# Softmax attention stage: the transposed weights copied out by two engines, and the values issued one unit later

## The edit

For each unit, ScalarE now copies only the transposed weights of head 0 (512 columns), and VectorE those of head 1, with a semaphore `e_td` of its own; on VectorE the copy of unit n-1 stands between the row maxima of unit n+1 and the reciprocal of unit n. On TensorE, values(q), which consumes the units 2q and 2q+1, is issued behind the transposes of unit 2q+2 and no longer behind those of unit 2q+1; the last one follows the loop.

```diff
@@ def turn(n):
                 if n:
                     p.wait_ge(e_tc, n)
+                    p.wait_ge(e_td, n)
                 else:
                     p.wait_ge(r_ln, 3)
@@ def values(q):
                 p.wait_ge(e_tc, 2 * q + 2)
+                p.wait_ge(e_td, 2 * q + 2)
@@ att_pe, the loop
                 turn(n)
                 if n == 1:
                     rope_rot_pe(p, 2)
-                if n % 2 == 1:
-                    values(n // 2)
+                if n % 2 == 0 and n:
+                    values(n // 2 - 1)
+            values(AN // 2 - 1)
@@ att_act, copy_t
-                a.activation(APT[n // 2 % 2][:, :, (n % 2) * P:(n % 2 + 1) * P],
-                             aux[:, 0:2, :].rearrange("p j (s t) -> p (j s) t", t=P), ACT.Copy).then_inc(e_tc, 1)
+                a.activation(APT[n // 2 % 2][:, 0:TB, (n % 2) * P:(n % 2 + 1) * P],
+                             aux[:, 0, :].rearrange("p (s t) -> p s t", t=P), ACT.Copy).then_inc(e_tc, 1)
@@ att_dve
+            def copy_t(n):
+                v.wait_ge(turned, n + 1)
+                if n == 0:
+                    v.wait_ge(z_hi, 12)
+                if n % 2 == 0 and n >= 4:
+                    v.wait_ge(valued, n // 2 - 1)
+                v.tensor_copy(APT[n // 2 % 2][:, TB:2 * TB, (n % 2) * P:(n % 2 + 1) * P],
+                              aux[:, 1, :].rearrange("p (s t) -> p s t", t=P)).then_inc(e_td, 1)
+
             row_max(0)
             for n in range(AN):
                 if n + 1 < AN:
                     row_max(n + 1)
+                if n:
+                    copy_t(n - 1)
                 v.wait_ge(e_p, 2 * n + 2)
@@ att_dve, after the loop
+            copy_t(AN - 1)
             out_lo(ATT_H // 2 - 1)
```

More of the change, by code:

```diff
@@ L1393, in build @@
         scored, e_max, e_p, e_rc, e_pn = sem("scored"), sem("e_max"), sem("e_p"), sem("e_rc"), sem("e_pn")
-        turned, e_tc, valued = sem("turned"), sem("e_tc"), sem("valued")
+        turned, e_tc, e_td, valued = sem("turned"), sem("e_tc"), sem("e_td"), sem("valued")
         A_MAX, A_SUM, A_RC = small[:, 0:32], small[:, 32:64], small[:, 64:96]
```

## The computation

```python
def block(q_blk):
    s = jnp.einsum('bkgqd,bksd->bkgqs', q_blk, kt).astype(jnp.float32) * scale
    p = jax.nn.softmax(s, axis=-1).astype(vt.dtype)
    return jnp.einsum('bkgqs,bksd->bkgqd', p, vt)
```

## The kernel as it stood

| what | value |
|---|---|
| measured time, median of 3 | 2050.46 us (2050.22 to 2051.16) |
| the profiled execution: its own time / its span | 2049.9 / 2048.1 us |
| TensorE busy | 1936.8 us (95%) |
| VectorE busy | 961.6 us (47%) |
| ScalarE busy | 729.8 us (36%) |
| attention, from 905 us to the start of `att_out` at 975.3 us | 70.3 us |

### Its profile

One profiled execution on the slowest core, in us unless ns is written; L12 is line 12 of the kernel. 1 busy time (PEld: TensorE's weight loads), 2 busy tenths in 40 slices (PEclk: granted clock), 3 DMA queues, 4 the chain that ended last, 5 costly groups with the idle time before them and its releaser, 6 DMA issues.

```text
span 2048.1 us, 24698 instructions
## 1 busy us (share of the span) xinstructions
PE 1936.8 (95%) x9394; PEld 1575.1 (77%) x9394; DVE 961.6 (47%) x1290; ACT 729.8 (36%) x855; POOL 775.6 (38%) x225
## 2 busy tenths in 40 slices
PE   5999999989999999777999999999898999999999
PEld 4878778778788877644778888887787787888887
DVE  5244533676505644855576326628958262111111
ACT  5244424343323334236432222233246342222221
POOL 3222314433344334210334444343475433434343
PEclk9999999999999999899999999999999999999999
DMA  4211112445345524100445346422221232223322
GB/s 166 86 62 62 62 62 72 175 139 192 122 153 185 186 84 146 42 21 1 165 161 188 105 172 203 147 91 72 103 81 46 82 103 82 78 92 108 102 77 98
DMA packets 45933, 223.90 MB, mean 109 GB/s; under 512 B 4880, under 2 KB 9104, under 8 KB 31008
## 3 DMA queue, kind: packets, MB, share of 16 engines
q1 hardware_dynamic: 45424, 221.00, 31.7%
q10 hardware_dynamic: 432, 1.84, 0.2%
HBM read 220.68 MB, written 2.13 MB: 109 GB/s over the span
## 4 chain that ended last, share of the span: by engine, by line
issue 55%; PE 26%; POOL 13%; DVE 5%; ACT 1%; DMA 0%; POOLq 0%; SPq 0%; DVEq 0%; ACTq 0%
PE pairs L461 13%; POOL wl L2061 12%; PE pairs L485 5%; PE pairs L476 2%; PE pairs L778 2%; PE pairs L785 1%; DVE arena L1955 1%; DVE arena L1939 1%; PE pairs L504 1%; DVE arena L401 1%; ACT wh L427 0%; PE aux L843 0%; PE aux L831 0%; DVE arena L1948 0%; DMA raw<-in_w 0%
## 5 line engine op out<-in xcount | busy, mean ns | idle before, releaser
L2061 POOL TENSOR_TENSOR wl<-raw,wh 128x2048 fp32r<-128x2048 f32 (+2 forms) x173 | 714.7, 4132 | 1253.0 <-ACT wh L427 1253.0
L461 PE MATMUL pairs<-xh,wh 128*128 128x512 f32 x1176 | 465.9, 396 | 36.1 <-POOL wl L2061 22.5
L461 PE MATMUL pairs<-xh,wl 128*128 128x512 f32 x1176 | 462.6, 393 | 0.0
L461 PE MATMUL pairs<-xl,wh 128*128 128x512 f32 x1176 | 462.4, 393 | 0.0
L427 ACT ACTIVATE wh<-raw 128x2048 fp32r<-128x2048 f32 x173 | 329.9, 1908 | 270.1 <-PE pairs L485 165.2
L461 PEld LDWEIGHTS pairs<-xh,wh 128*128 128x128 f32 x1176 | 224.0, 190 | 87.7 <-issue 17.9
L461 PEld LDWEIGHTS pairs<-xh,wl 128*128 128x128 f32 x1176 | 224.0, 190 | 47.5 <-issue 1.0
L461 PEld LDWEIGHTS pairs<-xl,wh 128*128 128x128 f32 x1176 | 223.7, 190 | 47.2
L485 PE MATMUL pairs<-zh,wh 128*128 128x512 f32 x518 | 204.3, 394 | 7.0 <-POOL wl L2061 7.0
L485 PE MATMUL pairs<-zh,wl 128*128 128x512 f32 x518 | 202.9, 392 | 0.0
L485 PE MATMUL pairs<-zl,wh 128*128 128x512 f32 x518 | 202.7, 391 | 0.0
(11 more groups left out here) (308 smaller groups left out, 2995.6 us busy)
## 6 DMA issues: line engine op xcount, KB each, us to landing
raw<-in_w SPq DMA_DIRECT2D x115, 1024.0 KB, 5.0
arena<-in_ada SPq DMA_DIRECT2D x96, 512.0 KB, 4.4
raw<-in_w SPq DMA_DIRECT2D x48, 704.0 KB, 4.1
raw<-in_w SPq DMA_DIRECT2D x10, 512.0 KB, 3.6
arena<-mx_rows SPq DMA_DIRECT2D x16, 256.0 KB, 3.5
h<-in_xT SPq DMA_DIRECT2D x4, 512.0 KB, 8.4
outT<-h SPq DMA_DIRECT2D x8, 256.0 KB, 4.6
arena<-in_pool ACTq DMA_DIRECT2D x1, 1024.0 KB, 8.2
```

The costliest lines, as they stand in the source:

```text
L461: mm = p.matmul(pairs[:, 2 * slot + m, :], w[:, slot, at:at + P], src[part][:, k, :], start=(k == 0 and w is wh and part == 0), stop=(k == ...
L2061: g.tensor_tensor(wl[:, slot, 0:w], raw[:, slot, 0:w], wh[:, slot, 0:w].bitcast(F), ALU.subtract).then_inc(lo_done, 1)
```

## Timing with the edit

The kernel needs nearly the same time, 0.16% less.

| | before | after |
|---|---|---|
| median of 20 executions | 2051.15 us (2049.10 to 2052.83) | 2047.76 us (2046.19 to 2049.29) |
| ratio to before, 95% interval | | 0.9984 (0.9977 to 0.9990) |
| the profiled execution: its time / its span | 2049.9 / 2048.1 us | 2048.02 / 2046.2 us |
| first transposes to the start of `att_out`, profiled | 68.89 us | 67.28 us |

The change is faster by 0.16%, some 3.4 us. The attention stage of the profiled executions became 1.6 us shorter. Executions of one kernel differ by three to six microseconds, and the profiled ones differ in code that nobody touched too: the first transposes begin at 906.39 us before and at 907.75 us after.

What follows compares the result with a forecast made beforehand. No engine was full; a closed chain of 7.5 us a pair bounded the attention stage. Some 3 us won, less 1.2 at the start and 0.5 at the end, net 1 to 2, gave 2048.6 us, range 2045.6 to 2050.9.

Steps and rivals of the forecast that it cites:

- The chain: Attention stage, pair of units: ScalarE's 1.1 us copy leaves the closed loop, VectorE's 0.65 enters; 7.5 us becomes 7.1.
- The forecast of 7.1 us for a pair: Attention loop through the even unit: 1.1 + 1.9 + 1.2 + 1.15 + 0.65 + 1.1 = 7.1 us.
- the forecast gains of 0.4 and 0.8: Attention pairs gain about 0.4 us, about 0.8 where a drain held up ScalarE's copy; five pairs give some 3 us.
- The price of VectorE's copy: Attention stage, VectorE between maxima and scaling: one added half copy, 512 PSUM columns, estimated at 0.65 us.
- The start: Start of the attention stage, with the rotary work: two added copies on VectorE's chain cost about 1.2 us.
- way to the other side: Attention: VectorE copy about 1 us, half clock for some first values, no loop gain, about 2055 us; slower chance 0.06.
- The end: End of the attention stage: last but one pair's values cost about 0.5 us; a held clock gives up to 1.6.
- The sum: Whole attention stage: some 3 us won, less about 1.2 and 0.5, for a net gain of 1 to 2 us.

## Looking back

### Why the prediction was right, and which terms were off

**What made the kernel faster is the place of the values, not the split of the copy.** With the values alone moved behind the following unit's transposes the kernel took 2044.42 us against 2050.99 before (ratio 0.9975, 0.9964 to 0.9985); with the copy alone split between ScalarE and VectorE it took 2057.91 us (ratio 1.0034, 1.0022 to 1.0046; most of that loss is at the start, where the first values then wait for VectorE). Both together took 2047.76 us against 2051.15 (ratio 0.9984, 0.9977 to 0.9990). The split takes back part of what the order gains: a pair of units took 6.35 us without it and 6.95 with it. That rests on the profiled stage, as the intervals of the two times overlap.

- **The chain: right.** The prediction said that the change takes the 1.1 us of ScalarE's copy out of the closed chain through a pair of units and puts VectorE's copy, estimated at 0.65 us, in. TensorE's wait of 1.11 us ahead of the values is gone. The new copy took 0.68 us, and without it (values moved only) a pair took 6.35 us against 6.95, so its price in the chain is 0.60. The forecast of 7.1 us for a pair was 0.15 too long. The four pairs from the fifth unit to the twelfth took 27.78 us in place of 30.82; by the forecast gains of 0.4 and 0.8 they would have won 2.4 us, and they won 3.04.
- **The price of VectorE's copy.** The page "VectorE: DVE Perf Modes" of the Trainium skill, in the section "Why PSUM operands drop a tier", says that an operand in PSUM holds a float32 instruction to VectorE's basic rate. The trace agrees: the copy of 512 columns out of PSUM took 0.68 us, and the two scalings of 512 columns in SBUF together 0.88.
- **The start: mis-sized.** The prediction charged 1.2 us for two VectorE copies beside the rotary work (the position embedding of the later heads, done between the first units), and nothing for the new place of the values (the lower clock stood only in its way to the other side); from the first transposes to those of the fifth unit the change lost 2.58 us (25.81 against 23.23), although 16 matmuls of values have left that stretch. With only the values moved it took 24.83 us: the place of the values cost 1.60 us, and the split of the copy 0.98 more. So the charge for the copies was about right, and the missing term is the place of the values. Before, the first values ran in the wait for the rotary work:

```profile
918.84 1.95 PE L1524 MATMUL aux<-arena 128*64 128x256 f32 x16 [1.41 <-DVE arena L1455]
...
922.20 1.09 PE L1512 MATMUL aux<-cst,arena 128*128 128x128 f32 x8 [0.35 <-DVE arena L1635]
```

  After, TensorE had a gap of 4.31 us ahead of the third transposes:

```profile
919.07 1.13 PE L1499 MATMUL pairs<-arena 64*128 64x512 f32 x4
...
924.51 1.97 PE L1513 MATMUL aux<-cst,arena 128*128 128x128 f32 x8 [4.31 <-DVE arena L1649]
...
926.40 3.18 PE L1526 MATMUL aux<-arena 128*64 128x256 f32 x16
...
930.58 1.09 PE L1513 MATMUL aux<-cst,arena 128*128 128x128 f32 x8
```
```profile
916.00:924.50 8.50, 4.20 (x9) 1.12 (x7) 5.19 (x8) 2.04 (x5) 0.00 (x0) 0.70 0.00 0
924.50:930.60 6.10, 6.09 (x29) 3.52 (x29) 2.73 (x5) 1.94 (x5) 0.00 (x0) 0.64 0.01 3
```

  This is the timeline after, and the stretches around the end of the gap with the granted clock (0.70 and 0.64) as the third number from the end. Eight transposes took 1.97 us in place of 1.09, sixteen values 3.18 in place of 1.95: they ran for the most part at the lower of the clock's two levels, 1.2 GHz and not 2.4. The Trainium skill, page "TensorE: Matmul & The Clock Gate", section "What's actually happening", tells of a gate that sets the rate by how busy TensorE has just been; the trace agrees, with 1.97 us behind the wait of 4.31 us and 1.09 us behind the one of 0.35. With the first values put back into the gap, and the copy ahead of them moved to where VectorE waits anyway, the third transposes ran in 1.09 us, the first values in 1.95, and the start took 22.01 us. By these times 2.1 of the 3.8 us won there are the clock (0.88 for the transposes, 1.23 for the values), an estimate.
- **The end: right, with its condition.** The prediction charged 0.5 us for the values of the last but one pair standing in the end, and offered up to 1.6 back if the clock held for the last values. It held: the last values took 1.95 us and not 3.60, and from the thirteenth unit's transposes to `att_out` it took 13.69 us in place of 14.84, 1.15 less. The last values before, and after:

```profile
971.74 3.60 PE L1524 MATMUL aux<-arena 128*64 128x256 f32 x16 [1.11 <-ACT arena L1571]
```
```profile
973.15 1.95 PE L1526 MATMUL aux<-arena 128*64 128x256 f32 x16 [0.88 <-DVE arena L1636]
```

  With the values of the last but one pair put back to their old place the last ones took 3.29 us, and the end was 2.24 us longer than in the changed kernel (one execution).
- **The sum.** The prediction expected 1 to 2 us net, and the stage of the profiled executions gave 1.6 (67.28 against 68.89). That this agrees is in part luck: with the clock held at the end the prediction's own terms give 2.9 us (3, less 1.2 and 0.5, plus 1.6), and the 1.4 us more that the start lost took that back, while the errors of the other terms nearly cancelled. The measured medians differ by 3.4 us (2.1 to 4.7 by the interval). The 1.8 us between the two were not found in the stage. Ahead of it the profiled execution after was 1.36 us longer than the one before (907.75 against 906.39 us), and behind it 1.65 us shorter (1071.17 against 1072.82 us), in code that the change does not touch; in the six kernels profiled here the stretch behind ran from 1071.2 to 1075.2 us, so one trace of each kernel cannot say whether the change has a part in it. That stays open. So does whether a better start is worth anything: the kernel with the start put back won 3.8 us in the stage, but took 2047.84 us, as long as the full change; its profiled execution took 4.0 us more behind the stage, where over 50 us TensorE's granted clock was 0.90, and 0.97 in the full change.
- **The way to the other side** that was named, a VectorE copy of 1 us and a time of about 2055 us, did not happen: the copy took 0.68. Its second half, TensorE at the lower clock for the first values, did: they took 3.18 us in place of 1.95. The 2055 us are more than the terms give: with no gain in the loops and the 1.7 us charged for the start and the end, the time is about 2052, and the lower clock at the start cost 2.1 us more by the estimate above.

### What to carry to other kernels

When work waits for a copy of what the same engine has just produced, put the next independent work of that engine in between; this alone took the pair of units from 7.5 or 7.9 us to 6.35. Do not share out the copy as well without reading which engine the new chain runs through: here it ran through VectorE, and half the copy moved there cost 0.60 us a pair, while ScalarE's whole copy no longer held anything up. Look also at what the moved work used to fill: moved alone, the values left a gap of 3.64 us at the start, where the first of them had stood (4.31 with the split), and they filled one of 1.21 us between the last two transposes.

### What the runs showed of the hardware

Small gaps of TensorE can cost twice, once as a wait and again in what runs next. With the values of the last but one pair back in their old place, the last values stood behind idle times of 1.77 and 0.87 us around eight transposes, and took 3.29 us in place of 1.95. With those values between the last two transposes, as in the changed kernel, the last ones took 1.95 us, although TensorE had idled for 1.89 us ahead of all this and for 0.88 us just before them. A single gap of this size need not cost the clock: in the middle of the stage before, one wait of 1.11 or 1.46 us in each pair of units, besides one of 0.24 or less, left the granted clock at 1.00 over 30.82 us. Transposes follow the clock as other matmuls do: eight took 1.09 us at full clock and 1.97 us in the slower stretch.
